# A decoder layer on one core: split rows of their own for the first expert block, unused matmuls in TensorE's waits, a fourth late gate, the first weight chunk in halves

## The chip, the core and the metric

The kernel runs on one core of a Trainium2 chip. The core has five engines, each with its own instruction stream in program order: TensorE (PE, matmuls; its weight loads stand in the trace as PEld), VectorE (DVE), ScalarE (ACT), GpSimd (POOL) and SyncE (SP, which here only issues DMAs). They wait for one another by semaphores. SBUF is the working memory, PSUM takes the results of matmuls, in eight banks. The metric is device time in microseconds for one execution; smaller is better.

## The reference

One decoder layer over 512 tokens of width 1024: a mixing block with three branches, then a mixture of 16 experts.

```python
h = rms_norm(x, norm_mix[l])
proj = h @ w_in[l]
(rq, rk, rv, rg, fq, fk, fv, ff, mq, g_ret, g_fox, g_mem) = jnp.split(proj, split_points, axis=-1)
...
merged = (jax.nn.sigmoid(g_ret) * y_ret + jax.nn.sigmoid(g_fox) * y_fox
          + jax.nn.sigmoid(g_mem) * y_mem)
x = x + merged @ w_out[l]
x = x + grouped_moe(rms_norm(x, norm_ffn[l]), router_w, router_bias, w_gate[l], w_up[l], w_down[l])

def grouped_moe(h, ...):       # a sigmoid router picks one group of four experts, then two experts in it
    ...
    for e in range(N_EXPERTS):
        a = jax.nn.silu(t @ w_gate[e]) * (t @ w_up[e])
        out = out + gates[:, e:e + 1] * (a @ w_down[e])
```

y_ret is a retention branch, y_fox a softmax attention with forget gates (16 heads), y_mem an attention into 256 memory tokens. All inputs and outputs are float32.

## The kernel before

**Split operands.** Each fp32 operand of the large products is split into a rounded part (hi, written by ScalarE as a copy to fp32r) and the rest (lo, written by VectorE as a subtraction); TensorE then makes three matmuls, hi·hi, hi·lo and lo·hi, for one product. Small products (statistics, transposes, one-hot gathers) run on plain fp32, where one matmul of the program leaves two records in the trace.

**Weight stream.** All weights of the mixing block come in `CHUNKS`, pieces of 128 x 1024 (512 KB) in the order in which they are used. SyncE loads them into a ring of `RAW` = 4, ScalarE (`split_hi`) and VectorE (`split_lo`) write them into a ring of `SPLIT` = 3, and `quarter(c, q)` on TensorE uses a chunk in four quarters of 6 matmuls of 128 x 512 each, 24 for a chunk. A slot in the split ring is free again when the chunk that was in it is used (`w_used`). Every engine runs through the same list of slots, four for a chunk; the table `STEPS` says after which slot the small steps (norms, attention scores, transposes) stand. On ScalarE and VectorE, `after_chunk` and the split of the chunk two further on come at the head of a chunk's slots.

**Start.** The first eight chunks are `fv`. Their left operand is x times a gain, split as `o_split` tile by tile from eight tiles of `xT`. SyncE issues two tiles of `xT` and one chunk in turn, four times. `squares_of_x` on ScalarE writes the hi parts of the eight tiles with the first three chunks' hi parts between them, then eight squares; GpSimd adds the squares up (lines 1682 and 1685, seven additions). In slot 13, after 84 matmuls, comes `x_stat` (lines 625 and 627): the mean square, a matmul on GpSimd's sum, for which TensorE waits. From it ScalarE and VectorE make the normalised input of the next chunks.

**Gates of the FoX branch.** `g_fox` has eight chunks. ScalarE evacuates each with a sigmoid into `gate`. The last pair of attention heads is still in work during the first of them, and its softmax needs another table of ScalarE. So the first `LATE_GATES` = 3 are only copied, and their sigmoids are made in front of that of the fourth, where the table is loaded once. VectorE's scaling of the probabilities (line 1403), ahead of the transposes of line 587, stands in VectorE's stream behind `split_lo` of the chunk two further on.

**Router.** At the end of the mixing block, `row_turn` and `row_logit` (lines 599 and 609) transpose the rows and make the router's logits, in matmuls of 128 and 16 columns. VectorE then ranks the experts (`sel_ready`), TensorE counts positions (line 761, `pos_done`), VectorE makes the one-hot matrix `in_first` of the tokens of the first block (`first_hot`, line 1546).

**Experts.** Tokens are packed into blocks of 128 of one expert; 16 blocks here. A block takes 12 chunks of weights (8 of gate and up, 4 of down), each in 6 matmuls (`use_chunk`, line 794), over a ring of 12 raw and `E_SPLIT` = 4 split slots; `expert_hi` and `expert_lo` (line 1487) write the split. The rows of block 0 come from a product of `h2` with `in_first` (line 768, 32 matmuls, in two halves: `first_half`), those of later blocks from a DMA gather by token number (`gather_rows`), then eight transposes (`turn_rows`, line 782) and a split (`split_rows`, `rows_lo`). Both kinds of rows were written into the same buffer `xe_split`. The gather needs the row numbers: `row_numbers` on TensorE (line 776) and `rows_i` on VectorE (line 1580). `lane_weights` (line 807) makes the router's weight of each row. After block 0's eight chunks of gate and up, `turn_rows` and `turn_hidden` follow and a loop over the other 15 blocks, with one pass of 72 matmuls of 128 x 512.

Of the kernel before, what the change touches and what calls it, by code (L numbers as in the profile page):

```python
# [28 lines left out]
ALU = mybir.AluOpType  # L29
# [26 lines left out]
LATE_GATES = 3  # L56
# [119 lines left out]
def mixing_and_experts(nc, dram):  # L176
    assert D == 1024 and S == 512 and M == 256
    ctx = ExitStack()
    with ctx:
# [80 lines left out]
        xe_split = o_flat[:, 0:2 * KT * P].rearrange("p (a k s) -> p a k s", a=2, k=KT)  # L260
        he_split = o_flat[:, 2 * KT * P:2 * (KT + FT) * P].rearrange("p (a f s) -> p a f s", a=2, f=FT)
# [52 lines left out]
        hi_ready, lo_ready = sem("hi_ready"), sem("lo_ready")  # L314
        w_used = sem("w_used")
# [48 lines left out]
        lane_w_ready, lane_w_done = sem("lane_w_ready"), sem("lane_w_done")  # L364
        cum_zero, id_ready = sem("cum_zero"), sem("id_ready")
# [142 lines left out]
        def _(pe):  # L508
            mm = nc.tensor.matmul

            def before_chunk(c):
                kind, i = CHUNKS[c]
                pe.wait_ge(lo_ready, c + 1)
# [25 lines left out]
            def quarter(c, q):  # L539
# [72 lines left out]

            for slot in range(last_slot):
# [140 lines left out]
            row_logit(1, TT - 1)  # L754
            pe.wait_ge(tab_r, 2)
# [7 lines left out]
            last.then_inc(pos_done, 1)  # L763
            pe.wait_ge(h2_ready, TT)
# [7 lines left out]

            def row_numbers():
                for j in range(2 * TT):
                    pe.wait_ge(hot_ready, j + 1)
                    last = mm(ps[:, 4, 0:IDX_COLS], lane_hot[:, j, :], block_ids[:, j, :], start=(j == 0), stop=(j == 2 * TT - 1))
                last.then_inc(rows_done, 1)
# [43 lines left out]
            pe.wait_ge(x_landed, 16)  # L821
            turn_rows()
# [20 lines left out]
        def _(act):  # L843
# [31 lines left out]
            def squares_of_x():  # L875
                act.wait_ge(gains_in, 16)
                for k in range(KT):
                    if k % 2 == 0:
                        act.wait_ge(x_in[k // 2], 16)
                    run(o_split[:, 0, k, :], xT[:, k, :], ACT.Copy, scale=gains[:, G_MIX + k:G_MIX + k + 1]).then_inc(u_hi, 1)  # L880
                    if k % 2 and k // 2 <= AHEAD:
# [292 lines left out]
            for k in range(FT, BLOCK_CHUNKS):  # L1174
                if k == FT + E_SPLIT:
                    for h in range(2):
                        act.wait_ge(first_half, h + 1)
                        run(xe_split[:, 0, 4 * h:4 * h + 4, :], ps[:, 2 + h, :].rearrange("p (k s) -> p k s", k=4),
# [30 lines left out]
        def _(dve):  # L1209
# [123 lines left out]

            link(nc.vector.memset(cst[:, 0:1], EPS))
            nc.vector.memset(cst[:, 1:2], 1.0).then_inc(cum_zero, 1)
            dve.wait_ge(gains_in, 16)
            for k in range(KT):
                dve.wait_ge(u_hi, k + 1)
                nc.vector.scalar_tensor_tensor(o_split[:, 1, k, :], xT[:, k, :], gains[:, G_MIX + k:G_MIX + k + 1],
                                               f(o_split[:, 0, k, :]), ALU.mult, ALU.subtract).then_inc(u_lo, 1)  # L1340
                if k % 2 and k // 2 < AHEAD:
# [148 lines left out]
            def first_rows_lo(h):  # L1490
                dve.wait_ge(first_hi, h + 1)
                V.tensor_tensor(xe_split[:, 1, 4 * h:4 * h + 4, :], ps[:, 2 + h, :].rearrange("p (k s) -> p k s", k=4),
                                f(xe_split[:, 0, 4 * h:4 * h + 4, :]), ALU.subtract).then_inc(first_lo, 1)
# [72 lines left out]
            first_rows_lo(0)  # L1566
            expert_lo(0, FT + 2, 2)
            first_rows_lo(1)

# [8 lines left out]
            expert_lo(0, FT + 3, 3)  # L1578
            dve.wait_ge(rows_done, 1)
            V.tensor_scalar(rows_i[:], ps[:, 4, 0:IDX_COLS], NO_ROW, None, ALU.add).then_inc(rows_ready, 1)  # L1580
# [285 lines left out]
```

## Time and profile before

| what | us |
|---|---|
| median of 3 runs (1248.17 to 1252.32) | 1251.67 |
| the profiled execution, own time | 1251.33 |
| its span, first to last instruction | 1249.5 |
| TensorE busy in the span | 1194.9 (96%) |
| VectorE, ScalarE, GpSimd busy | 739.3, 670.3, 322.6 |
| first matmul begins | 9.03 |
| 16 expert blocks, first chunk to last matmul | 942.2 to 1236.7 |
| mean granted clock of TensorE, share of full speed | 0.986 |

Times of rows are from the start of the span. The profile's granted clock is a share of 2.4 GHz: 1.00 is the level of 2.4 GHz, 0.50 that of 1.2 GHz, and a value between is a mean over a stretch with both. A row of the timeline merges neighbouring instructions of one kind: start, length, what, how often, and in brackets the idle time of the engine ahead of it and what ended it.

### The profile page before, as it was taken

To read this page: it belongs to the slowest core of one execution; us is meant where nothing else is said; L and a number is where in the kernel's file an instruction comes from. 1 tells how busy PE (TensorE), PEld (TensorE's weight loads), DVE (VectorE), ACT (ScalarE), POOL (GpSimd) and SP (SyncE) were. 2 spreads that over 40 slices of the span, in tenths; PEclk is the share of its full clock that TensorE was granted. 3 is DMA by queue.
4 is the path that set the end of the run, shared out by engine and by line. 5 is a ranking of instruction groups with operands and counts; after the bars stand their busy time and mean duration, and the time that the engine had idled before them with its cause. 6 is when DMAs were issued, how large, how long until landed. Compare 5 with 4: busy or idle time off the path is not lost.

```text
span 1249.5 us, 16581 instructions
## 1 busy us (share of the span) xinstructions
PE 1194.9 (96%) x5559; PEld 950.0 (76%) x5559; DVE 739.3 (59%) x1045; ACT 670.3 (54%) x1030; POOL 322.6 (26%) x278
## 2 busy tenths in 40 slices
PE   7999999989999999999999999999968999999995
PEld 5876666668888777778888777778857888888884
DVE  4756556532323465543555554345366999999994
ACT  5456666642122244344535445633254888888884
POOL 3066546300002254342104353000000222232221
PEclk9999999999999999999999999999969999999998
DMA  6221111113223222223224521124375999999992
GB/s 237 97 71 51 52 51 51 35 51 102 92 94 109 89 89 76 77 84 118 89 97 136 168 84 51 51 80 163 106 269 195 361 388 390 386 382 384 384 386 28
DMA packets 57081, 193.84 MB, mean 155 GB/s; under 512 B 9338, under 2 KB 10106, under 8 KB 56896
## 3 DMA queue, kind: packets, MB, share of 16 engines
q1 hardware_dynamic: 51648, 183.14, 40.3%
q0 software_dynamic: 5088, 9.74, 3.4%
q8 instruction: 35, 0.57, 0.2%
q10 hardware_dynamic: 288, 0.21, 0.1%
q14 instruction: 22, 0.18, 0.0%
HBM read 189.09 MB, written 12.58 MB: 161 GB/s over the span
## 4 chain that ended last, share of the span: by engine, by line
PE 87%; ACT 3%; DVE 3%; POOL 2%; issue 2%; DMA 2%; POOLq 0%; ACTq 0%; SPq 0%; DVEq 0%
PE ps L579 40%; PE ps L794 20%; PE ps L572 11%; PE ps L673 2%; ACT work L861 2%; PE ps L587 2%; PE ps L693 2%; PE ps L720 1%; PE ps L707 1%; PE ps L676 1%; PE ps L782 1%; PE ps L745 1%; PE ps L653 1%; PE ps L557 1%; PE ps L733 1%
## 5 line engine op out<-in xcount | busy, mean ns | idle before, releaser
L579 PE MATMUL ps<-h_split,w_split 128*128 128x512 f32 x1752 | 443.8, 404 | 0.0
L579 PEld LDWEIGHTS ps<-h_split,w_split 128*128 128x128 f32 x1752 | 325.0, 188 | 88.7 <-issue 23.4
L1223 DVE TENSOR_TENSOR w_split<-big,w_split 128x1024 fp32r<-128x1024 f32 x137 | 190.3, 1390 | 166.9 <-ACT w_split L861 165.9
L794 PE MATMUL ps<-h_split,o_split 128*128 128x512 f32 x1152 | 272.5, 394 | 6.2 <-DVE h_split L1487 4.8
L794 PEld LDWEIGHTS ps<-h_split,o_split 128*128 128x128 f32 x1152 | 214.7, 189 | 50.6 <-DVE h_split L1487 5.3
L861 ACT ACTIVATE h_split<-big 128x1024 fp32r<-128x1024 f32 (+1 forms) x200 | 206.5, 1044 | 67.8 <-PE ps L794 34.9
L1487 DVE TENSOR_TENSOR h_split<-big,h_split 128x1024 fp32r<-128x1024 f32 x192 | 229.1, 1221 | 18.5 <-ACT h_split L861 14.0
L861 ACT ACTIVATE w_split<-big 128x1024 fp32r<-128x1024 f32 x137 | 144.2, 1054 | 111.7 <-PE ps L579 57.2
L579 PE MATMUL ps<-o_split,w_split 128*128 128x512 f32 (+1 forms) x768 | 156.7, 363 | 1.1 <-DVE work L1294 0.9
L579 PEld LDWEIGHTS ps<-o_split,w_split 128*128 128x128 f32 x768 | 131.0, 188 | 23.8 <-issue 1.9
L861 ACT ACTIVATE work<-ps 128x512 f32<-128x512 f32 (+1 forms) x96 | 51.3, 540 | 122.8 <-PE ps L579 41.4
L1657 POOL TENSOR_TENSOR work<-work 128x512 f32<-128x512 f32 (+1 forms) x29 | 35.0, 1208 | 275.4 <-ACT work L861 275.4
L572 PE MATMUL ps<-w_split,h_split 128*128 128x512 f32 x336 | 77.7, 390 | 0.0
L572 PE MATMUL ps<-w_split,o_split 128*128 128x512 f32 x288 | 68.6, 399 | 9.2 <-DVE w_split L1223 9.0
L572 PEld LDWEIGHTS ps<-w_split,h_split 128*128 128x128 f32 x336 | 62.8, 188 | 12.9
L861 ACT ACTIVATE big<-ps 128x512 f32<-128x512 f32 (+3 forms) x102 | 46.1, 485 | 48.3 <-PE ps L579 31.5
L572 PEld LDWEIGHTS ps<-w_split,o_split 128*128 128x128 f32 x288 | 55.1, 193 | 21.1 <-DVE w_split L1223 9.6
L861 ACT ACTIVATE work<-work,stat 128x128 f32<-128x128 f32 (+3 forms) x64 | 35.6, 557 | 49.6 <-DVE stat L1390 38.8
L861 ACT ACTIVATE o_split<-ps 128x512 fp32r<-128x512 f32 x66 | 37.3, 592 | 43.0 <-PE ps L693 21.5
L1726 POOL COPY row_i<-rows_i 128x1 int32 (+1 forms) x16 | 5.7, 358 | 186.8 <-DVE rows_i L1580 164.1
L1745 POOL DMA_INDIRECT out_x<-work,out_i x15 | 24.0, 1598 | 94.6 <-ACT work L861 94.6
L1390 DVE CUSTOM_DVE_ANT_0 work<-ps,work 128x128 f32<-128x128 f32 (+3 forms) x64 | 28.7, 485 | 30.2 <-PE ps L676 30.2
(212 smaller groups left out, 1209.8 us busy)
## 6 DMA issues: line engine op xcount, KB each, us to landing
big<-in_experts SPq DMA_DIRECT2D x192, 512.0 KB, 6.6
big<-in_w SPq DMA_DIRECT2D x137, 512.0 KB, 3.3
big<-in_xT SPq DMA_DIRECT2D x4, 512.0 KB, 7.0
big<-in_x SPq DMA_DIRECT2D x1, 2048.0 KB, 7.9
out_x<-big SPq DMA_DIRECT2D x4, 512.0 KB, 4.0
h<-big SPq DMA_DIRECT2D x4, 512.0 KB, 7.3
work<-in_decay POOLq DMA_DIRECT2D x4, 256.0 KB, 3.0
big<-in_memT SPq DMA_DIRECT2D x1, 1024.0 KB, 5.6
```

The costliest lines, as they stand in the source:

```text
L572: last = mm(ps[:, bank, :], x[:, a, 2 * kp + kk, tt * P:(tt + 1) * P], w[:, kk * 512:(kk + 1) * 512], start=(kp == 0 and kk == 0 and n == ...
L579: last = mm(out, w[:, k * P:(k + 1) * P], x[:, a, k, :], start=(k == 0 and n == 0), stop=(k == KT - 1 and n == 2))
L587: last = nc.tensor.transpose(ps[:, TURN + n % 2, k * P:(k + 1) * P], (prob if n < soft["mem", 0] else mem_p)[:, n % 2, k * P:(k + 1) * P], ...
L673: mm(ps[:, SCORE + e, 0:P * (r + 1)], fox_q[rows, pair % 2, r * P:(r + 1) * P], fox_k[rows, pair % 2, 0:P * (r + 1)], start=True, stop=False)
L693: last = mm(ps[FOX_DIM * e:FOX_DIM * (e + 1), PV, k * P:], fv[:, k, head * FOX_DIM:(head + 1) * FOX_DIM], fox_pt[:, e, k, k * P:], start=( ...
L794: last = mm(ps[:, first_bank + half, :], x[:, a, kk, :], w[:, half * 512:(half + 1) * 512], start=(kk == 0 and n == 0), stop=(kk == depth ...
L861: return nc.scalar.activation(out, in_, func, **kw)
L1223: nc.vector.tensor_tensor(w_split[:, 1, c % SPLIT, :], raw[:, c % RAW, :], f(w_split[:, 0, c % SPLIT, :]), ALU.subtract).then_inc(lo_ready, 1)
L1390: nc.vector.tensor_tensor_reduce(logits[:, j % 2, 0:w], ps[:, SCORE + j % 2, 0:w], mask_w[:, S - w:S], 1.0, 3.0e38, ALU.add, ALU.min, stat ...
L1487: V.tensor_tensor(ew_split[:, 1, k % E_SPLIT, :], e_raw[slot], f(ew_split[:, 0, k % E_SPLIT, :]), ALU.subtract).then_inc(e_lo, 1)
L1657: link(tt_(t, v, r, ALU.mult))
L1745: nc.gpsimd.indirect_dma_start(dram["out"], row(out_i[:, 0:1], 0), y_rows, None, bounds_check=S - 1, oob_is_err=False, compute_op=ALU.add) ...
```

## The change

1. **First expert block.** The split rows of block 0 get a buffer of their own, `x_first`; `xe_split` holds gathered rows only. On TensorE `row_numbers` moves from behind block 0's second chunk to the middle of the one-hot product; `turn_rows` for block 1 moves from behind all eight chunks to behind the sixth; `lane_weights` moves from behind the sixth to the end. On VectorE the block table and `rows_i` come ahead of the split of block 0's rows and of two expert splits; the weights' arithmetic comes two expert splits later. On ScalarE `split_rows` comes ahead of the silu, on VectorE `rows_lo` ahead of `hidden(0)`, and the weights' copies behind it.
2. **Unused matmuls.** `keep_busy` issues matmuls whose result nobody reads: 7 of 256 columns at the start (on zeros), 28 of 128 columns ahead of the wait for `sel_ready`, 14 ahead of the wait for `first_hot`.
3. **Gates.** `LATE_GATES` goes from 3 to 4.
4. **Start.** The first chunk and the first two tiles of `xT` are loaded in halves, in turn, and split in halves; TensorE's first two quarters wait for the first half only.

```diff
-LATE_GATES = 3
+LATE_GATES = 4
...
+        x_first = o_flat[:, 4096:4096 + 2 * KT * P].rearrange("p (a k s) -> p a k s", a=2, k=KT)
...
+                if c == 0:
+                    sp.dma_start(raw[:, 0, 0:512], dram["w"][0][:, 0:512]).then_inc(w_half_in, 16)
+                    sp.dma_start(xT[:, 0, :], dram["xT"][:, 0, :]).then_inc(x_half_in, 16)
+                    sp.dma_start(raw[:, 0, 512:1024], dram["w"][0][:, 512:1024]).then_inc(landed[0], 16)
+                    sp.dma_start(xT[:, 1, :], dram["xT"][:, 1, :]).then_inc(x_in[0], 16)
+                    continue
...
-                pe.wait_ge(lo_ready, c + 1)
+                if c == 0:
+                    pe.wait_ge(half_lo, 1)
+                else:
+                    pe.wait_ge(lo_ready, c + 1)
...
+                if c == 0 and q == 2:
+                    pe.wait_ge(lo_ready, 1)
...
+            def keep_busy(bank, a, b, times):
+
+                for _ in range(times):
+                    mm(ps[:, bank, 0:b.shape[-1]], a, b, start=True, stop=True)
+
+            pe.wait_ge(idle_zero, 1)
+            keep_busy(7, fox_raw[:, 0, 0:P], fox_raw[:, 0, 0:2 * P], 7)
...
+            keep_busy(6, ident[:], ident[:], 28)
             pe.wait_ge(tab_r, 2)
             pe.wait_ge(sel_ready, 1)
...
+            keep_busy(6, ident[:], ident[:], 14)
             pe.wait_ge(h2_ready, TT)
             pe.wait_ge(first_hot, 1)
...
+                if k == 3:
+                    row_numbers()
...
-                use_chunk(0, FT + k, xe_split, k, KT, 0)
-                if k == 1:
-                    row_numbers()
+                use_chunk(0, FT + k, x_first, k, KT, 0)
                 if k == 5:
-                    lane_weights()
+                    pe.wait_ge(x_landed, 16)
+                    turn_rows()
+            lane_weights()
...
-            pe.wait_ge(x_landed, 16)
-            turn_rows()
             turn_hidden(0)
...
             def squares_of_x():
+                act.wait_ge(w_half_in, 16)
+                run(w_split[:, 0, 0, 0:512], raw[:, 0, 0:512], ACT.Copy).then_inc(half_hi, 1)
                 act.wait_ge(gains_in, 16)
                 for k in range(KT):
-                    if k % 2 == 0:
+                    if k == 0:
+                        act.wait_ge(x_half_in, 16)
+                    elif k == 1:
+                        act.wait_ge(landed[0], 16)
+                        run(w_split[:, 0, 0, 512:1024], raw[:, 0, 512:1024], ACT.Copy).then_inc(hi_ready, 1)
+                        act.wait_ge(x_in[0], 16)
+                    elif k % 2 == 0:
...
-            silu_gate(0, BLOCK_CHUNKS)
             act.wait_ge(xe_turned, 1)
             split_rows()
+            silu_gate(0, BLOCK_CHUNKS)
...
-                if k == FT + E_SPLIT:
+                if k == FT + E_SPLIT + 2:
                     dve.wait_ge(hot2_ready, 2)
...
+            dve.wait_ge(xe_hi, 1)
+            rows_lo()
+            hidden(0)
             dve.wait_ge(lane_w_done, 1)
```

TensorE, end of the router and block 0, before (line 609 is the last logits, 761 the positions, 768 the one-hot product, 794 expert chunks, 776 the row numbers, 807 the weights, 782 the gathered rows, 801 the hidden):

```order
L609 MATMUL ps<-work 128x16 x8
L761 MATMUL ps<-o_split 128x80 x5
L768 MATMUL ps<-work,big 128x128 x32
L794 MATMUL ps<-h_split,o_split 128x512 x12
L776 MATMUL ps<-w_split 128x24 x8
L794 MATMUL ps<-h_split,o_split 128x512 x24
L807 MATMUL ps<-w_split 128x48 x8
L794 MATMUL ps<-h_split,o_split 128x512 x12
...
L782 MATMUL ps<-ident,work 128x128 x8
L801 MATMUL ps<-ident,work 128x128 x4
```

and now, at the same place (the lines are those of the changed file; 630 is `keep_busy`):

```order
L623 MATMUL ps<-work 128x16 x8
L630 MATMUL ps<-ident 128x128 x28
L783 MATMUL ps<-o_split 128x80 x5
L630 MATMUL ps<-ident 128x128 x14
L797 MATMUL ps<-work,big 128x128 x16
L789 MATMUL ps<-w_split 128x24 x8
L797 MATMUL ps<-work,big 128x128 x16
L819 MATMUL ps<-h_split,o_split 128x512 x36
L807 MATMUL ps<-ident,work 128x128 x8
L819 MATMUL ps<-h_split,o_split 128x512 x12
L832 MATMUL ps<-w_split 128x48 x8
...
L826 MATMUL ps<-ident,work 128x128 x4
```

The row numbers (8 matmuls of 24 columns) now split the one-hot product, and the gathered rows are transposed two chunks earlier.

VectorE in the same place, before, from the one-hot lanes (1563) on (1492 splits the rows of block 0, 1487 an expert chunk, 1571 to 1576 make the block table, 1580 the row numbers):

```order
L1563 TENSOR_TENSOR w_split<-work 128x512 x2
L1492 TENSOR_TENSOR o_split<-ps,o_split 128x512
L1487 TENSOR_TENSOR h_split<-big,h_split 128x1024
L1492 TENSOR_TENSOR o_split<-ps,o_split 128x512
L1571 TENSOR_TENSOR work<-work 128x384
L1573 TENSOR_REDUCE work<-work 128x24
L1574 TENSOR_SCALAR work<-work 128x24
L1575 CAST blocks_i<-work 128x24
L1576 TENSOR_SCALAR blocks_i<-work 128x1
L1487 TENSOR_TENSOR h_split<-big,h_split 128x1024
L1580 TENSOR_SCALAR rows_i<-ps 128x24
```

and now:

```order
L1602 TENSOR_TENSOR w_split<-work 128x512 x2
L1606 TENSOR_TENSOR work<-work 128x384
L1608 TENSOR_REDUCE work<-work 128x24
L1609 TENSOR_SCALAR work<-work 128x24
L1610 CAST blocks_i<-work 128x24
L1611 TENSOR_SCALAR blocks_i<-work 128x1
L1614 TENSOR_SCALAR rows_i<-ps 128x24
L1531 TENSOR_TENSOR o_split<-ps,o_split 128x512
L1526 TENSOR_TENSOR h_split<-big,h_split 128x1024
L1531 TENSOR_TENSOR o_split<-ps,o_split 128x512
L1526 TENSOR_TENSOR h_split<-big,h_split 128x1024
```

The table and the row numbers moved ahead of four splits.

ScalarE at the fourth FoX gate, before (`big<-ps 128x3x128` takes over transposed probabilities, `big<-big` are late sigmoids, `big<-ps 128x512` is a gate's own, `w_split` a chunk's hi part):

```order
L861 ACTIVATE big<-ps 128x3x128 x2
L861 ACT_TABLE_LOAD
L861 ACTIVATE big<-big 128x512 x3
L861 ACTIVATE big<-ps 128x512
L861 ACTIVATE w_split<-big 128x1024
L861 ACTIVATE big<-ps 128x4x128 x2
L861 ACTIVATE o_split<-ps 128x512
```

and now:

```order
L884 ACTIVATE big<-ps 128x3x128 x2
L884 ACTIVATE big<-ps 128x512
L884 ACTIVATE w_split<-big 128x1024
L884 ACTIVATE big<-ps 128x4x128 x2
L884 ACTIVATE o_split<-ps 128x512
L884 ACT_TABLE_LOAD
L884 ACTIVATE big<-big 128x512 x4
L884 ACTIVATE big<-ps 128x512
L884 ACTIVATE w_split<-big 128x1024
```

The table load and the late sigmoids moved one chunk back, behind the last transposed probabilities.

## Rows read from the trace of the kernel before

**Rows 1.** Page, part 4: chain that ended last, shares by engine.
```profile
PE 87%; ACT 3%; DVE 3%; POOL 2%; issue 2%; DMA 2%; POOLq 0%; ACTq 0%; SPq 0%; DVEq 0%
```

**Rows 2.** TensorE's waits: line <- waited for: us in total, times, longest.
```profile
PE ps L572 <- DVE w_split L1223: 9.0, 1, 9.0
PE ps L761 <- DVE o_split L1514: 6.9, 1, 6.9
PE ps L587 <- DVE work L1403: 6.4, 5, 4.4
```

**Rows 3.** Timeline, 0 to 35 us: start, length, engine, line, what, count, idle before.
```profile
5.11 1.33 ACT L861 ACTIVATE o_split<-big,gains 128x512 fp32r<-128x512 f32 x2 [2.17 <-DMA gains<-in_gains]
...
9.03 21.30 PE L572 MATMUL ps<-w_split,o_split 128*128 128x512 f32 x84 [9.03 <-DVE w_split L1223]
...
17.76 10.06 POOL L1685 TENSOR_TENSOR work<-work 128x512 f32<-128x512 f32 x6
...
17.91 2.22 DVE L1223 TENSOR_TENSOR w_split<-big,w_split 128x1024 fp32r<-128x1024 f32 x1 [1.46 <-ACT w_split L861]
...
28.79 1.23 DVE L1223 TENSOR_TENSOR w_split<-big,w_split 128x1024 fp32r<-128x1024 f32 x1 [3.55 <-ACT w_split L861]
...
30.16 1.02 PE L625 MATMUL ps<-work,avg 128*128 128x512 f32 x2
```

**Rows 4.** GpSimd's six additions of line 1685: shortest, median, longest in ns.
```profile
L1685 POOL TENSOR_TENSOR work<-work x6: 1288/1294/2094, 17.8 to 26.5; 128x512 f32<-128x512 f32 x6
```

**Rows 5.** Timeline, 245 to 300 us: ScalarE and TensorE at the fourth gate.
```profile
266.61 1.28 ACT L861 ACT_TABLE_LOAD   x1
...
269.96 1.04 ACT L861 ACTIVATE w_split<-big 128x1024 fp32r<-128x1024 f32 x1
...
273.00 1.94 PE L587 MATMUL ps<-ident,work 128*128 128x128 f32 x8 [4.43 <-DVE work L1403]
```

**Rows 6.** Busy time by stretch there: stretch, engines busy (count), granted clock, DMA.
```profile
273.00:276.81 3.81, 3.81 (x15) 3.11 (x15) 0.45 (x1) 1.20 (x2) 0.00 (x0) 0.60 0.39 138
```

**Rows 7.** Timeline of TensorE, 905 to 985 us: router to the loop's first pass.
```profile
926.09 1.26 PE L761 MATMUL ps<-o_split 128*128 128x80 f32 x5 [6.93 <-DVE o_split L1514]
...
932.25 10.22 PE L768 MATMUL ps<-work,big 128*128 128x128 f32 x64 [4.91 <-DVE work L1546]
...
957.63 1.09 PE L782 MATMUL ps<-ident,work 128*128 128x128 f32 x8 [0.59 <-DMA work<-h,row_i]
...
962.36 12.62 PE L794 MATMUL ps<-h_split,o_split 128*128 128x512 f32 x48 [3.19 <-DVE h_split L1487]
```

**Rows 8.** Busy time by stretch, 935 to 975 us, with the granted clock.
```profile
935.00:938.00 3.00, 3.00 (x16) 3.00 (x16) 2.69 (x6) 0.00 (x0) 0.00 (x0) 0.50 0.50 195
938.00:942.20 4.20, 4.20 (x39) 4.20 (x38) 1.82 (x2) 0.60 (x1) 0.00 (x0) 0.98 0.00 1
...
962.40:975.00 12.60, 12.60 (x50) 10.30 (x51) 11.49 (x11) 10.08 (x12) 0.56 (x1) 0.88 0.91 298
```

**Rows 9.** Timeline of VectorE and ScalarE, 936 to 958 us.
```profile
936.61 1.29 DVE L1563 TENSOR_TENSOR w_split<-work 128x512 fp32r<-128x512 f32 x2
...
943.75 0.55 DVE L1571 TENSOR_TENSOR work<-work 128x384 f32<-128x384 f32 x1
...
945.35 0.15 DVE L1576 TENSOR_SCALAR blocks_i<-work 128x1 int32<-128x1 f32 x1
...
946.55 0.17 DVE L1580 TENSOR_SCALAR rows_i<-ps 128x24 int32<-128x24 f32 x1
...
949.02 4.63 DVE L1487 TENSOR_TENSOR h_split<-big,h_split 128x1024 fp32r<-128x1024 f32 x4
...
957.08 0.60 ACT L861 ACTIVATE work<-ps 128x512 f32<-128x512 f32 x1 [7.10 <-PE ps L794]
```

**Rows 10.** Chain that ended last, in order of time: the first gather's DMA.
```profile
948.85 8.74 DMA work<-h,row_i
```

**Rows 11.** Busy time by stretch: one pass of the expert loop, TensorE first, VectorE third.
```profile
982.00:999.70 17.70, 17.70 (x86) 14.74 (x85) 16.56 (x17) 15.28 (x19) 4.66 (x5) 1.00 1.01 363
```

More of the change, by code:

```diff
@@ L763, in _, with row_numbers @@
             last.then_inc(pos_done, 1)
+            def row_numbers():
+                for j in range(2 * TT):
+                    pe.wait_ge(hot_ready, j + 1)
+                    last = mm(ps[:, 4, 0:IDX_COLS], lane_hot[:, j, :], block_ids[:, j, :], start=(j == 0), stop=(j == 2 * TT - 1))
+                last.then_inc(rows_done, 1)
+            keep_busy(6, ident[:], ident[:], 14)
             pe.wait_ge(h2_ready, TT)
@@ L771, in _ @@
                     last.then_inc(first_half, 1)
[L773 to L777, printed above, removed]
+                if k == 3:
+                    row_numbers()
             def turn_rows():
@@ L875, in squares_of_x @@
             def squares_of_x():
+                act.wait_ge(w_half_in, 16)
+                run(w_split[:, 0, 0, 0:512], raw[:, 0, 0:512], ACT.Copy).then_inc(half_hi, 1)
                 act.wait_ge(gains_in, 16)
                 for k in range(KT):
-                    if k % 2 == 0:
+                    if k == 0:
[5 more added lines that the diff above has]
+                    elif k % 2 == 0:
                         act.wait_ge(x_in[k // 2], 16)
                     run(o_split[:, 0, k, :], xT[:, k, :], ACT.Copy, scale=gains[:, G_MIX + k:G_MIX + k + 1]).then_inc(u_hi, 1)
-                    if k % 2 and k // 2 <= AHEAD:
+                    if k % 2 and 0 < k // 2 <= AHEAD:
                         split_hi(k // 2)
@@ L1177, in _ @@
                         act.wait_ge(first_half, h + 1)
-                        run(xe_split[:, 0, 4 * h:4 * h + 4, :], ps[:, 2 + h, :].rearrange("p (k s) -> p k s", k=4),
+                        run(x_first[:, 0, 4 * h:4 * h + 4, :], ps[:, 2 + h, :].rearrange("p (k s) -> p k s", k=4),
                             ACT.Copy).then_inc(first_hi, 1)
@@ L1332, in lo_part @@
                                         ALU.subtract).then_inc(o_lo, 1)
+            nc.vector.memset(fox_raw[:, 0, 0:2 * P], 0.0).then_inc(idle_zero, 1)
             link(nc.vector.memset(cst[:, 0:1], EPS))
             nc.vector.memset(cst[:, 1:2], 1.0).then_inc(cum_zero, 1)
+            dve.wait_ge(half_hi, 1)
+            nc.vector.tensor_tensor(w_split[:, 1, 0, 0:512], raw[:, 0, 0:512], f(w_split[:, 0, 0, 0:512]),
+                                    ALU.subtract).then_inc(half_lo, 1)
             dve.wait_ge(gains_in, 16)
             for k in range(KT):
+                if k == 1:
+                    dve.wait_ge(hi_ready, 1)
+                    nc.vector.tensor_tensor(w_split[:, 1, 0, 512:1024], raw[:, 0, 512:1024],
+                                            f(w_split[:, 0, 0, 512:1024]), ALU.subtract).then_inc(lo_ready, 1)
                 dve.wait_ge(u_hi, k + 1)
@@ L1340, in _ @@
                                                f(o_split[:, 0, k, :]), ALU.mult, ALU.subtract).then_inc(u_lo, 1)
-                if k % 2 and k // 2 < AHEAD:
+                if k % 2 and 0 < k // 2 < AHEAD:
                     split_lo(k // 2)
@@ L1577, in _ @@
                             ALU.add).then_inc(blocks_ready, 1)
-            expert_lo(0, FT + 3, 3)
             dve.wait_ge(rows_done, 1)
             V.tensor_scalar(rows_i[:], ps[:, 4, 0:IDX_COLS], NO_ROW, None, ALU.add).then_inc(rows_ready, 1)
+            first_rows_lo(0)
+            expert_lo(0, FT + 2, 2)
+            first_rows_lo(1)
+            expert_lo(0, FT + 3, 3)
             V.tensor_tensor(by_token(hot2[:, 0]), by_token(t64a), low.unsqueeze(2).to_broadcast([P, TT, N_EXPERTS]),
@@ L1622, in _ @@
             dve.sem_inc(w_lane_ready, 1)
-            hidden(0)
-            dve.wait_ge(xe_hi, 1)
-            rows_lo()
             with dve.Fori(0, turns) as turn:
```

9 lines of the change are left out of this document (4 added, 5 removed).

## The prediction

> **What bounds the kernel now.** I read the page's chain first: TensorE carries 87% of it [rows 1], so a change counts by how much sooner TensorE gets through. Next came TensorE's own waits [rows 2]; the three longest are the three places that the change touches: 9.0 us before the first matmul, 6.9 us on the router's ranking, 4.4 us on a softmax scaling. Last I read the timelines round these places [rows 3, 5, 7, 9], and the stretches for the granted clock [rows 6, 8], since TensorE's idle time costs twice here: once itself, and once more where the clock is at 0.50 afterwards. In the expert loop TensorE is busy for all of a pass, 17.70 of 17.70 us, at 1.00 [rows 11], so the loop's 15 passes simply follow their start. The sum is made against the profiled execution, 1251.33 us (span 1249.5 and 1.83 around it); it lies 0.34 us under the median of 1251.67.
>
> **Start: first chunk in halves, 7 unused matmuls.** Before, ScalarE begins on two tiles of x at 5.11, when the gains land, and the first matmul is at 9.03 [rows 3]. With halves, one tile's hi part (1.33 / 2, about 0.7) and its lo part on VectorE, taken as about as long again with hops, give 6.7 for the first matmul, 2.3 sooner; if the halves land no sooner than the whole, the gain is 0. The 84 matmuls took 21.30 us [rows 3], and the clock may spare up to some 2 us of this: at the loop's rate of 12.62 x 0.88 / 48 = 0.231 us each [rows 7, 8] they take 19.4. TensorE then arrives at x_stat between 26.1 (at full clock) and 28.0, where it arrived at about 30.2.
>
> But x_stat also waits for GpSimd's sum, whose additions run from 17.76 to 27.82 [rows 3]. They start when the last x tiles have landed and been split, which the halves don't move: the same bytes come first. So the sum becomes the wait, and with it most of the clock's gain and part of the earlier start are hidden. It may even end later. One of VectorE's chunk splits beside the additions took 2.22 us [rows 3], the one after them, at 28.79, 1.23; and the slowest addition took 2.09 where the median is 1.29 [rows 4]. The split at 28.79 waits for the third chunk to be used, which now happens at about 6.7 + 72 x 0.231 = 23.3; it falls among the additions and costs them one more 2.09 - 1.29 = 0.8. The sum ends at 28.65, x_stat begins at 28.7 instead of 30.16. **Term: 1.45 us**, bounds 0 and 2.3 (sum as before, 27.85). The 7 unused matmuls end before the first needed one even at half clock by the records of line 768, 7 x 2 x 2 x 0.19 = 5.3 us from about 1 us on, so they cost nothing.
>
> The Trainium skill, SBUF — State Buffer, "Who interferes with whom", says that a VectorE instruction with two inputs in SBUF contends with a GpSimd instruction that reads SBUF, and that one blocks for the whole of the other. By that rule the extra split costs the sum most of a split, about 1.2, and the start would gain 1.05; with no contention it would gain 2.3. The longest addition (2.09) agrees that one is held, for less than a whole split.
>
> **A fourth late gate.** Before, the table load begins at 266.61, three late sigmoids and the gate's own follow, and ScalarE reaches the next chunk's hi part at 269.96 [rows 5]. VectorE's lo part and, behind it, the softmax scaling follow, and TensorE's transposes start at 273.00 after 4.43 us of waiting. Now one copy stands there; table and sigmoids took 269.96 - 266.61 = 3.35, a copy about 0.5 (four evacuations and sigmoids fit into 2.07 us behind the table load), so everything comes 2.85 sooner. TensorE was ready at 268.57; it still waits 1.6 us. Behind the long wait the granted clock was 0.60 over 3.81 us [rows 6]; at 1.00 the same work takes 3.81 x 0.60 = 2.3, which is 1.5 less. I take it that 1.6 us of waiting, behind full work, doesn't bring the clock down. **Term: 2.85 + 1.5 = 4.35 us**, bounds 2.85 (the clock falls as before) and 4.4. What the table, four late sigmoids and the gate's own now delay is the gate after: 1.28 + 5 x 0.52 = 3.9 us of ScalarE behind `o_split`, while TensorE works 24 x 0.231 = 5.5 us on the next gate's chunk; only after that does it need this gate's PSUM bank, and the next hi part a chunk later still. Some 1 us of cover is left; without it the cost is what ScalarE is late, up to 1 us.
>
> **Router and block 0.** First the 28 unused matmuls, 56 records. TensorE is free at 926.09 - 6.93 = 919.16 [rows 7]. At full clock a record of this shape takes 4.20 / 39 = 0.108, at half 3.00 / 16 = 0.19 [rows 8], so they take 6.0 to 10.5 us in a gap of 6.9. The clock is low here: after its wait at line 768 it stayed at 0.50 for some 5.8 us (932.25 to 938); over the first 12.6 us of the loop 0.88 means some 3.0 us at half [rows 8]. By the first they take 30 records at half and 26 at full, 8.5 us; by the second 16 and 40, 7.3. I take the middle: 1.0 us late on `sel_ready`. This is 0 at best and 3.6 at worst. The counting matmuls (1.26 us at 0.50 [rows 7]) then take half. Net, `first_hot` comes 0.4 later, at 932.5 in old time. The 14 take 3.0 at full clock in a gap of 4.9.
>
> The Trainium skill, TensorE: Matmul & The Clock Gate, "The mechanism" (row and column tiling), says that matmuls begin and end strictly in program order. It speaks against this edit: with it the unused matmuls that outlast the gap delay the needed ones by the 1.0; could the needed ones pass, the sum would be 1.0 better. No row shows a matmul passing another.
>
> From there by steps, in old time. Lanes (5.8 us after `first_hot`) are ready at 938.3; the table (943.75 to 945.50, 1.75 [rows 9]) at 940.1; the row numbers at 940.3, where they were at 946.7. The one-hot product runs at full clock: half of 64 records x 0.108 = 3.45 until 936.1, a wait for the lanes, 8 small matmuls (about 0.9) until 939.1, the other half until 942.6, against 942.2 before. Then eight chunks of 6 x 0.231 = 1.39 and the transposes (1.09 [rows 7]) make 12.2, until 954.8, if nothing waits. VectorE's splits of chunks 4 to 7 (4.63 / 4 = 1.16 to 1.23 each, with 2.3 of weights' arithmetic between, 946.7 to 949.02 [rows 9]) are done by about 952, a chunk ahead. The gather took 8.74 us [rows 10], beside the next expert's weight loads; now it leaves at 940.3 + 2.2 = 942.5 and lands, if it takes as long, by 951.2; TensorE asks at 942.6 + 6 x 1.39 = 950.9. Nearly hidden; each microsecond later costs one. At the end come the silu (0.60), a hi part (1.04), a lo part (1.23) and hops, about 3.1: `split_rows` and `rows_lo` are done under chunks 6 and 7. The loop starts at 957.9, not 962.36: 4.45. Its first 12.6 us ran at 0.88 behind a wait of 3.19; that wait is now about 1 us, so 12.6 x 0.12 = 1.5 comes on top. **Term: 6.0 us**, bounds 1.5 (all 28 at half, the clock falls again) and 7.2 (no overrun).
>
> **Sum:** 1.45 + 4.35 + 6.0 = 11.8; 1251.33 - 11.8 = **1239.5 us**. The loop and the tail are unchanged.
>
> **Rivals.**
> (a) The shortened waits still bring the clock down. For it: the wait of 3.19 did, and the 4.43; against: both are longer than what is left (about 2.5 at x_stat, 1 before the loop). The start's 1.45 and the loop's 1.5 are lost: 1242.5.
> (b) The 28 unused matmuls run at half clock throughout and become the router's bound: 3.6 late, nothing gained at line 761, and part of the one-hot product at half. The third term falls to 2.5: 1243.0.
> (c) The gather is the new wait: if it lands at 957.6 as before, chunks 6 and 7 and the 3.1 us follow the transposes, and the loop starts at 964.6, 2.2 later than before. With the clock's 1.5 the third term is -0.7: 1246.2. Against: it leaves 6 us sooner.
> (d) The gates don't do what they say: the scaling is held by something else and TensorE still waits to 273: 1243.9.
> (e) Slower. VectorE becomes the loop's bound. It is busy 16.56 of 17.70 us of a pass [rows 11], 12 splits of 1.16 to 1.23 in it. The loop now starts right behind its first split at full clock, without the slow first pass that lets VectorE get ahead. Were splits held by GpSimd as at 17.91, to 1.45 on average, a pass would cost 12 x 0.23 - 1.14 = 1.6 more, 24 us in 15 passes: 1263.5. It decides from 1.32 per split (no gain below), and outweighs all gains at 1.38. Against: with GpSimd busy 4.66 of 17.70 no slow split shows in the loop.
>
> **Numbers.** The forecast has 0.58, (a) 0.15, (b) 0.10, (c) 0.07, (d) 0.05, (e) 0.05. About 0.3% (3.75 us) is what a measurement of this kernel can tell from no change. Faster by more is everything but (e) and the part of (c) that meets another loss: 0.89; the same 0.06; slower 0.05. Low end: start 2.3, gates 4.4, experts 7.2 sum to 13.9, 1237.4, and the three runs spread by 4 us, so 1236.5. High end: start 0 with (b) or (a) with a late gather, 1245.0.
>
> **What would show it.** Right: first matmul near 6.7; TensorE waiting for GpSimd's sum before x_stat, to about 28.7; a wait of 1.6 us at the scaling with the clock at 1.00 behind it; unused matmuls that end 1 us after `sel_ready`; block 0's first chunk no sooner behind the last logits than before, but the loop's first chunk 4 to 5 us sooner, at 1.00 from the start. Wrong: the sum's end under 28; a clock of 0.5 behind the gates' wait or in the loop's first pass; line 782's successor waiting on the gather's DMA; passes longer than 17.7 us.

## The result and the profile after

The changed kernel took 1244.39 us (median of 7 runs, 1243.71 to 1245.89) beside 1251.83 for the kernel before (7 runs). By the medians it is 7.4 us faster; the ratio over all runs is 0.9946, 95% interval 0.9935 to 0.9958. The forecast was 1239.5 us. The profiled execution took 1244.16 us with a span of 1242.3. The same landmarks in both traces show where the time went.

| first matmul of | before, us | after, us | so far gained |
|---|---|---|---|
| the first chunk (needed) | 9.03 | 7.04 | 1.99 |
| `x_stat` | 30.16 | 29.27 | 0.89 |
| the second statistics step, behind 60 us | 64.59 | 67.01 | -2.42 |
| the 72 behind the softmax scaling | 279.11 | 277.32 | 1.79 |
| the last 16 of the logits | 916.62 | 914.83 | 1.79 |
| the positions | 926.09 | 924.48 | 1.61 |
| the one-hot product | 932.25 | 930.12 | 2.13 |
| the expert loop | 962.36 | 955.23 | 7.13 |

**The start.** TensorE's timeline after; it answers to [rows 3].

```profile
4.75 2.06 PE L630 MATMUL ps<-work 128*128 128x256 f32 x6
7.04 19.29 PE L586 MATMUL ps<-w_split,o_split 128*128 128x512 f32 x84 [0.22 <-DVE o_split L1378]
29.27 1.47 PE L646 MATMUL ps<-work,avg 128*128 128x512 f32 x2 [2.94 <-POOL work L1723]
30.54 1.71 PE L648 MATMUL ps<-avg,work 128*128 128x2 f32 x8
```

The first matmul comes 2 us sooner and the 84 take 19.29 instead of 21.30 us, so TensorE is done 4 us sooner; then it waits 2.94 us for GpSimd's sum. Line 1723 is line 1685 of before, so its row answers to [rows 4].

```profile
L1723 POOL TENSOR_TENSOR work<-work x6: 1292/1678/2173, 18.2 to 27.1; 128x512 f32<-128x512 f32 x6
```

The median went from 1294 to 1678 ns, since three of the six additions are now long ones instead of two (2.17, 2.07, 2.06 us). One split more falls beside them: the last two, back to back, took 2.27 us each on average, where an undisturbed one takes 1.22. The first, which began before the addition beside it, took no longer than that; the addition, 0.20 us behind it, did.

```profile
18.22 2.17 POOL L1723 TENSOR_TENSOR work<-work 128x512 f32<-128x512 f32 x1
```
```profile
18.02 1.23 DVE L1254 TENSOR_TENSOR w_split<-big,w_split 128x1024 fp32r<-128x1024 f32 x1 [1.10 <-ACT w_split L884]
23.48 4.53 DVE L1254 TENSOR_TENSOR w_split<-big,w_split 128x1024 fp32r<-128x1024 f32 x2 [4.23 <-ACT w_split L884]
```

Behind the wait stands what the forecast left out: stretches after, with the granted clock in the third column from the end.

```profile
31.00:33.00 2.00, 2.00 (x8) 1.90 (x9) 0.00 (x0) 0.72 (x2) 0.00 (x0) 0.50 0.00 0
33.00:36.00 3.00, 3.00 (x8) 2.32 (x8) 1.22 (x5) 2.00 (x6) 0.00 (x0) 0.50 0.00 0
36.00:40.00 4.00, 4.00 (x17) 3.23 (x16) 3.76 (x7) 2.22 (x3) 0.00 (x0) 0.91 0.00 0
```

TensorE is busy throughout, at half the clock; in the kernel before, the stretch from 30 to 36 us has 1.00. The lead of 0.89 us at `x_stat` becomes a lag of 2.42: the new start costs time.

**The gates.** Timeline of ScalarE and TensorE after, and the stretch; they answer to [rows 5] and [rows 6].

```profile
272.47 1.22 PE L601 MATMUL ps<-ident,work 128*128 128x128 f32 x8 [1.46 <-DVE work L1442]
```
```profile
278.05 1.28 ACT L884 ACT_TABLE_LOAD   x1
279.35 2.19 ACT L884 ACTIVATE big<-big 128x512 f32<-128x512 f32 x4
```
```profile
272.47:276.30 3.83, 3.83 (x26) 2.67 (x28) 0.44 (x1) 1.19 (x2) 0.00 (x0) 1.00 0.42 137
```

The wait fell from 4.43 to 1.46 us, and the clock behind it is 1.00 instead of 0.60. The four late sigmoids now stand behind the table load at 278.05, and TensorE waits for none of them.

**The router and the first block.** TensorE's timeline after; it answers to [rows 7].

```profile
914.83 1.92 PE L623 MATMUL ps<-work 128*128 128x16 f32 x16
916.60 8.13 PE L630 MATMUL ps<-ident 128*128 128x128 f32 x56
924.48 0.73 PE L783 MATMUL ps<-o_split 128*128 128x80 f32 x5
925.04 3.37 PE L630 MATMUL ps<-ident 128*128 128x128 f32 x28
930.12 3.81 PE L797 MATMUL ps<-work,big 128*128 128x128 f32 x32 [1.71 <-DVE work L1585]
935.22 1.22 PE L789 MATMUL ps<-w_split 128*128 128x24 f32 x8 [1.29 <-DVE w_split L1602]
936.29 3.82 PE L797 MATMUL ps<-work,big 128*128 128x128 f32 x32
...
948.15 1.03 PE L807 MATMUL ps<-ident,work 128*128 128x128 f32 x8
...
955.23 12.57 PE L819 MATMUL ps<-h_split,o_split 128*128 128x512 f32 x48 [1.23 <-DVE h_split L1526]
```

The 56 records of the 28 unused matmuls begin where the logits end, at about 916.75. `sel_ready` came 6.93 us behind that point [rows 7], so about 923.7; the positions, which wait for both, begin 0.8 later. The row numbers now leave GpSimd as a gather at 940.26 and not at 948.85 [rows 10]:

```profile
937.35 0.17 DVE L1614 TENSOR_SCALAR rows_i<-ps 128x24 int32<-128x24 f32 x1
```
```profile
940.26 1.11 POOL L1757 DMA_INDIRECT work<-h,row_i  x1 [0.96 <-POOL row_i L1764]
```

The turning of its rows at 948.15 waits for nothing. But the wait ahead of the loop, shortened from 3.19 to 1.23 us, is followed by a clock as low as before: the first 48 matmuls take 12.57 us where [rows 7] has 12.62.

```profile
955.20:958.00 2.80, 2.77 (x7) 2.22 (x8) 2.80 (x3) 1.64 (x3) 0.00 (x0) 0.50 0.60 181
```

The loop itself is what it was; a pass, beside [rows 11]:

```profile
974.87:992.57 17.70, 17.70 (x85) 14.73 (x84) 16.57 (x17) 15.28 (x19) 3.94 (x5) 1.00 1.01 357
```

### The profile page after: what moved, and what is told of

It reads as the page before. It is cut to its first block, busy times and chain, and to the rows that moved or that the text cites. A ratio compares the mean times of both kernels' runs of the same rounds, so it can differ in the third digit from the quotient of the medians.

```text
span 1242.3 us, 16785 instructions
## 1 busy us (share of the span) xinstructions
PE 1207.7 (97%) x5657; PEld 961.1 (77%) x5657; DVE 740.1 (60%) x1047; ACT 671.5 (54%) x1032; POOL 325.0 (26%) x278
## 4 chain that ended last, share of the span: by engine, by line
PE 87%; POOL 3%; ACT 3%; DVE 3%; issue 2%; DMA 1%; SPq 0%; ACTq 0%; POOLq 0%; DVEq 0%
PE ps L593 40%; PE ps L819 21%; PE ps L586 9%; PE ps L694 2%; ACT work L884 2%; PE ps L714 2%; PE ps L601 1%; PE ps L741 1%; PE ps L728 1%; PE ps L697 1%; PE ps L766 1%; PE ps L807 1%; PE ps L674 1%; PE ps L571 1%; PE ps L754 1%
## 5 line engine op out<-in xcount | busy, mean ns | idle before, releaser
L884 ACT ACTIVATE w_split<-big 128x1024 fp32r<-128x1024 f32 (+1 forms) x138 | 144.5, 1048 | 108.2 <-PE ps L593 57.2
L1429 DVE CUSTOM_DVE_ANT_0 work<-ps,work 128x128 f32<-128x128 f32 (+3 forms) x64 | 28.7, 485 | 30.3 <-PE ps L697 30.3
```

Source lines behind the costliest of these rows:

```text
L884: return nc.scalar.activation(out, in_, func, **kw)
L1429: nc.vector.tensor_tensor_reduce(logits[:, j % 2, 0:w], ps[:, SCORE + j % 2, 0:w], mask_w[:, S - w:S], 1.0, 3.0e38, ALU.add, ALU.min, stat ...
```

## The experiments

Theory: the second cost of a wait, the low clock behind it, came with the new wait at `x_stat` and stayed where a wait was merely shortened; it went away at the gates alone. Rivals: the start lost its gain to something else (the halved DMAs, or the contention of VectorE and GpSimd); the unused matmuls pay by themselves. The kernel before took 1251.1, 1250.91 and 1251.28 us (medians of 11, 11 and 9 runs) beside the three sets; each ratio is to the one beside it.

**The start undone** (no halves, none of the 7; gates and experts as changed):

```diff
-                pe.wait_ge(half_lo, 1)
...
-            pe.wait_ge(idle_zero, 1)
-            keep_busy(7, fox_raw[:, 0, 0:P], fox_raw[:, 0, 0:2 * P], 7)
...
-            dve.wait_ge(half_hi, 1)
```

> The changed kernel with its start undone (no halves, no 7 unused matmuls). If the start costs time, as the two traces say (every landmark after 60 us 2.4 us later than before), it is about 2.4 us faster than the changed kernel, 1242.0, and x_stat stands at 30.2 again with the clock at 1.00 behind it. If the start only hides its gain and the trace's 2.4 us come from elsewhere, it is within 0.5 us of the changed kernel, 1244.4.

Measured: 1242.5 us, ratio 0.9934 (0.9921 to 0.9946). Its trace has no wait at `x_stat`, and full clock behind:

```profile
9.30 20.74 PE L575 MATMUL ps<-w_split,o_split 128*128 128x512 f32 x84 [9.30 <-DVE w_split L1233]
29.88 1.02 PE L633 MATMUL ps<-work,avg 128*128 128x512 f32 x2
```
```profile
31.00:33.00 2.00, 2.00 (x13) 1.76 (x13) 0.00 (x0) 1.25 (x3) 0.00 (x0) 1.00 0.60 225
```

With the first matmul 2.3 us later, the gates' transposes come 2.7 sooner (269.75 against 272.47). The interval overlaps that of the full change, so the times alone don't tell the start's sign; by the traces it costs 2.7 us until the router. At the loop 1.1 of this is left (954.11 against 955.23), since the logits' last 16 took 2.30 us here and 1.92 there, and the 28 unused matmuls 9.37 and 8.13.

**The 7 unused matmuls left out, halves kept:**

```diff
-            pe.wait_ge(idle_zero, 1)
-            keep_busy(7, fox_raw[:, 0, 0:P], fox_raw[:, 0, 0:2 * P], 7)
```

> The changed kernel without the 7 unused matmuls at the start; the halves stay. Theory of the clock at x_stat: TensorE starts at about 7.0 at half clock, arrives at x_stat at about 28.3, waits under 1 us for the sum, and the clock stays up: landmarks after 60 us 3.3 us sooner than in the changed kernel, time 1241.0 to 1242.6. Rival, that the 7 are needed because a full clock at the first matmul is worth its 2 us: 1246.4.

Measured: 1240.12 us, 0.9929 (0.9913 to 0.9945), a little under the range expected; four of the six runs lie between 1239.4 and 1240.3, two at 1244.5. The mean granted clock is 0.995 in the four and 0.990 and 0.992 in the two; the trace is of one of the four. In it the 84 matmuls take 22.06 us from 7.05 on, `x_stat` is at 28.98 without a wait, and the clock behind it is 1.00; the gates' transposes start at 268.97, 3.5 us sooner than in the full change.

```profile
28.98 1.10 PE L644 MATMUL ps<-work,avg 128*128 128x512 f32 x2
```
```profile
268.97 1.22 PE L601 MATMUL ps<-ident,work 128*128 128x128 f32 x8 [1.46 <-DVE work L1440]
```

So the halves are good, and the 7, which shorten the 84 to 19.29 us, only made TensorE early for a sum that is late. That they do so by the clock is not shown: the profile's granted clock reads 1.00 from 7 to 9 us with them and without.

**12 unused matmuls ahead of `x_stat`'s wait** (nothing needed moves; the wait is filled):

```diff
+                keep_busy(7, fox_raw[:, 0, 0:P], fox_raw[:, 0, 0:P], 12)
                 pe.wait_ge(x_sum, KT)
```

> The changed kernel with 12 more unused matmuls of 128 columns directly ahead of x_stat's wait for GpSimd's sum, about 2.6 us in a wait of 2.9. Theory: the cost of the start is the clock that falls behind that wait. Then x_stat begins at 29.3 as in the changed kernel, the clock stays at 1.00 over 30 to 36 us, landmarks are about 1 us earlier than before and the time is 1241.0 (3.4 less). Rival: the cost is the later sum itself (contention, later x tiles); then nothing changes, 1244.4, or it gets worse by what the matmuls overrun.

Measured: 1242.63 us, 0.9931 (0.9918 to 0.9944); 1241.0 was expected.

```profile
26.12 2.84 PE L630 MATMUL ps<-work 128*128 128x128 f32 x24
29.16 1.12 PE L647 MATMUL ps<-work,avg 128*128 128x512 f32 x2 [0.20 <-POOL work L1724]
```
```profile
30.00:36.00 6.00, 6.00 (x31) 5.01 (x30) 2.32 (x7) 4.34 (x10) 0.00 (x0) 1.00 0.10 36
```
```profile
269.15 1.22 PE L601 MATMUL ps<-ident,work 128*128 128x128 f32 x8 [1.46 <-DVE work L1443]
```

`x_stat` starts where it did (29.16 against 29.27) and the clock stays at 1.00, so the transposes of the gates come at 269.15, 3.3 us sooner. Little but the clock differs up to there, so this prices it: about 3.3 us. The halved loads and the contended sum are the same in both. Only half of it reached the loop (953.60, 1.6 sooner): behind the wait for the lanes, the second half of the one-hot product took 5.45 us instead of 3.82, the clock being 0.74 from 935 to 940.

**`x_stat` two slots later in TensorE's order**, so that needed matmuls stand in the wait:

```diff
-    put(13, "x_stat", 0)
+    put(15, "x_stat", 0)
```

> The changed kernel with x_stat two quarters later (12 matmuls of the chunk ahead of it), so TensorE comes to it at about 29.1, when the sum is done. Theory of the clock: no wait, no fall, and needed work in the gap; then VectorE's chain from x_stat to the first fq chunk, which had 1.3 us to spare before, is the next limit: landmarks 2.4 us earlier than before, time 1239.5 to 1240.7. If the sum's lateness were the cost by itself, x_stat would still begin at 29.3 and the time would be 1243 to 1244.

Measured: 1240.61 us, 0.9916 (0.9903 to 0.9929).

```profile
6.93 22.01 PE L586 MATMUL ps<-w_split,o_split 128*128 128x512 f32 x96
29.36 1.10 PE L646 MATMUL ps<-work,avg 128*128 128x512 f32 x2 [0.42 <-POOL work L1723]
```

The transposes of the gates start at 266.69: 5.8 us sooner than in the full change, the wait and the clock together. Against the kernel before the 72 matmuls behind them start 7.6 sooner (271.54 for 279.11); less the gates' 4.2 that is 3.4 us for the start, more than the 1.45 forecast. The loop starts 4.2 sooner, for here too the second half of the one-hot product took 5.44 us.

**The fourth late gate alone**, in the kernel before:

```diff
-LATE_GATES = 3
+LATE_GATES = 4
```

> The kernel before with the fourth late gate alone. Forecast term 4.35 (2.85 of wait, 1.5 of clock): 1247.3 to 1247.5, with a wait of 1.6 us at the scaling and the clock at 1.00 behind it. If the clock falls all the same: 2.85, 1248.8. If the scaling is held by something else: 1251.7.

Measured: 1246.2 us, 0.9964 (0.9950 to 0.9977), 4.9 us less than the kernel before. The wait is 1.46, the clock 1.00, and the 72 matmuls start at 274.62 instead of 279.11, 4.49 us sooner. Of this 0.21 was there at the second statistics step already (64.38 against 64.59), so the gate gives 4.28. The time is 1.1 us under the lowest expected, and the gate doesn't explain that: the later stretches differ too (the one-hot product took 9.12 us for 10.22, the loop's first 48 matmuls 13.87 for 12.62).

**The new order of the first block alone**, in the kernel before, without halves, unused matmuls or the fourth gate:

```diff
+                if k == 3:
+                    row_numbers()
-                use_chunk(0, FT + k, xe_split, k, KT, 0)
+                use_chunk(0, FT + k, x_first, k, KT, 0)
...
+                    pe.wait_ge(x_landed, 16)
+                    turn_rows()
+            lane_weights()
```

> Only the new order of the first expert block (its own split rows, row numbers ahead of the fourth chunk, the gather's rows turned behind the sixth, silu last): no halves, no 7, 28 or 14 unused matmuls, three late gates. From the traces with the new order the loop's first chunk stands 25.1 us behind the one-hot product's first matmul, where it stood 30.1 before: 4 to 5 us less than before, 1246 to 1247.5, with the logits and positions at the times of before. The rival, that part of the third term came from the unused matmuls and the order alone is worth 2 to 3 us, gives 1248 to 1249.

Measured: 1247.09 us, 0.9964 (0.9950 to 0.9977): 4.2 us. From the one-hot product's first matmul to the loop's it is 25.5 us (932.52 to 958.03) where it was 30.1. So the order alone gives 4.6 us, nearly the whole gain of the third term.

**The router's 28 and 14 unused matmuls left out:**

```diff
-            keep_busy(6, ident[:], ident[:], 28)
...
-            keep_busy(6, ident[:], ident[:], 14)
```

> The changed kernel without the 28 and the 14 unused matmuls of the router. Theory: they pay a little, since the clock is up for the one-hot product, but the 28 outlast the wait. Without them the counting matmuls begin 0.9 us sooner, at 0.50; the one-hot product's first half takes about 6.2 instead of 3.8 us, beside VectorE's lanes (5.8 us), so only about 0.8 us of net loss is left: 1245.2. Rival, that they carry the block's gain: 3 us slower, 1247.5. Rival, that they only cost: up to 1 us faster, 1243.4.

Measured: 1243.23 us, 0.9935 (0.9922 to 0.9948); with them 0.9946 (0.9935 to 0.9958). That is not the 1245.2 expected but near the 1243.4 of the rival that they only cost, though the intervals overlap.

```profile
923.87 1.26 PE L782 MATMUL ps<-o_split 128*128 128x80 f32 x5 [6.93 <-DVE o_split L1551]
930.03 5.34 PE L795 MATMUL ps<-work,big 128*128 128x128 f32 x32 [4.90 <-DVE work L1583]
935.13 1.22 PE L788 MATMUL ps<-w_split 128*128 128x24 f32 x8
936.20 3.82 PE L795 MATMUL ps<-work,big 128*128 128x128 f32 x32
...
955.14 11.19 PE L817 MATMUL ps<-h_split,o_split 128*128 128x512 f32 x48 [1.23 <-DVE h_split L1524]
```

The first half of the one-hot product runs at half clock, but until the lanes are there at 935.1, where TensorE otherwise waits: the row numbers start as in the full change (935.22). What the unused matmuls raised, the next wait hid. In this run the clock also held through the 1.23 us ahead of the loop, so the 48 took 11.19.

**3 and 5 unused matmuls ahead of the loop**, in its two last waits:

```diff
             lane_weights()
+            keep_busy(6, ident[:], ident[:], 3)
...
             turn_hidden(0)
+            keep_busy(6, ident[:], ident[:], 5)
```

> The changed kernel with 3 unused matmuls behind lane_weights and 5 behind turn_hidden(0), in the two short waits ahead of the expert loop (0.6 and 1.2 us). Theory: the clock falls there in all runs so far and the first pass loses about 1.4 us; filled, the first pass runs at 1.00: 1243.0. Rival: the clock falls all the same, since the small matmuls round it don't hold it up: 1244.4, or later by what the 5 overrun.

Measured: 1242.92 us, 0.9940 (0.9927 to 0.9953). The first 48 take 11.22 us at 1.00 instead of 12.57: 1.35 us of the 1.5 that the forecast had put down to the clock. In the traces without this filling the 48 took 12.49 us or more, but for one with 11.19; in the four with it they took 11.18 to 11.22. In the profiled run (1244.57, above the median) the second half of the one-hot product took 5.45, which took it back.

**All waits filled:** `x_stat` at slot 15, 24 instead of 28, 6 in the lanes' wait, 3 and 5 ahead of the loop:

```diff
-    put(13, "x_stat", 0)
+    put(15, "x_stat", 0)
...
-            keep_busy(6, ident[:], ident[:], 28)
+            keep_busy(6, ident[:], ident[:], 24)
...
+                    keep_busy(6, ident[:], ident[:], 6)
...
+            keep_busy(6, ident[:], ident[:], 3)
...
+            keep_busy(6, ident[:], ident[:], 5)
```

> The changed kernel with x_stat two quarters later, 24 instead of 28 unused matmuls ahead of the positions, 6 more in the wait for the lanes (in the middle of the one-hot product), and 3 and 5 ahead of the loop. If every loss that is left is the clock behind a short wait: start 5.8, router 0.9, loop 1.4 against the changed kernel's trace, 1236.3. If the clock falls in some of these places all the same: 1238 to 1240.6.

Measured: **1237.77 us** (1237.23 to 1237.9), 0.9896 (0.9882 to 0.9911), the fastest of all: 6.6 us under the full change by the medians, some 6 by the two ratios. It lies between the two forecasts, 1236.3 and 1238 to 1240.6.

```profile
925.40 3.81 PE L797 MATMUL ps<-work,big 128*128 128x128 f32 x32 [1.72 <-DVE work L1588]
929.04 1.50 PE L630 MATMUL ps<-ident 128*128 128x128 f32 x12
930.50 1.22 PE L789 MATMUL ps<-w_split 128*128 128x24 f32 x8
931.57 3.82 PE L797 MATMUL ps<-work,big 128*128 128x128 f32 x32
...
950.49 11.22 PE L820 MATMUL ps<-h_split,o_split 128*128 128x512 f32 x48
```

From 920 on, the clock is 1.00 in every stretch. The 24 still outlast `sel_ready`: 8.36 us, much of it at half clock (0.56 from 910 to 915).

**The same without the router's 24, 14 and 6:**

```diff
-            keep_busy(6, ident[:], ident[:], 24)
...
-            keep_busy(6, ident[:], ident[:], 14)
...
-                    keep_busy(6, ident[:], ident[:], 6)
```

> The combination before this one (statistics two slots later; unused matmuls behind sel_ready, in the lanes' wait and ahead of the loop; 1237.8 us) without the 24, the 14 and the 6 unused matmuls of the router, so only the 3 and 5 ahead of the loop stay. If unused matmuls behind the last logits only cost where they outlast TensorE's wait, as leaving them out alone showed (positions 0.6 us sooner in the trace), the positions start at about 918.9 instead of 919.75, the one-hot product's first half runs at 0.50 (5.3 us instead of 3.8) and ends when the lanes come, and the time is 1236.9 to 1237.5. The rival: they keep the clock up for the second half of the one-hot product and the first chunk; without them that half takes 5.4 instead of 3.8 and the time is 1238.5 to 1239.5.

Measured: 1239.41 us, 0.9900 (0.9884 to 0.9915): outside the 1236.9 to 1237.5 that I expected, in the rival's range, but not by the rival's mechanism.

```profile
925.63 6.14 PE L795 MATMUL ps<-work,big 128*128 128x128 f32 x32 [4.89 <-DVE work L1585]
931.53 1.04 PE L788 MATMUL ps<-w_split 128*128 128x24 f32 x8
932.42 3.82 PE L795 MATMUL ps<-work,big 128*128 128x128 f32 x32
```

The second half took 3.82, not 5.4; it was the first half that ran at half clock for longer (6.14) and outlasted the lanes, so the loop begins at 951.34, 0.85 later. The intervals overlap, and whether the router's unused matmuls pay stays open: about 1 us against them in one pair, about 1 for them in the other.

**The combination without the 7 at the start:**

```diff
-            pe.wait_ge(idle_zero, 1)
-            keep_busy(7, fox_raw[:, 0, 0:P], fox_raw[:, 0, 0:2 * P], 7)
```

> The combination (statistics two slots later; 24 in place of 28, 6 in the lanes' wait, 3 and 5 ahead of the loop) without the 7 unused matmuls at the start. If the clock that the 7 raise is worth about 1 us once x_stat waits for nothing but TensorE, the time is 1238.5 to 1239, with the 84 matmuls in about 22 instead of 21 us. The rival: x_stat ends no later without them since the sum sets its end, and the wait ahead of it shrinks to none, so the time stays at 1237.8 (1237.3 to 1238.3).

Measured: 1238.36 us, 0.9898 (0.9883 to 0.9913). `x_stat` comes 1.67 later (31.27) and the gates' transposes 1.64 later (268.56), as the first theory has it; the time lies between its range and the rival's. But the loop starts only 0.11 later (950.60), since here the 24 unused matmuls took 7.23 us and not 8.36, and the logits' last 16 took 1.92 and not 2.42. With `x_stat` moved, the 7 are worth 1.6 us until the router, and its clock decides how much of that arrives.

## Why the prediction was wrong

The time, 1244.39, lies inside the range (1236.5 to 1245.0), near its high end, and the sign is right; the forecast is 4.9 us off. In the profiled times, 4.66 us are missing, and the terms say where.

- **The start, the step that failed.** It reads: the sum becomes the wait, "x_stat begins at 28.7 instead of 30.16", term 1.45, bounds 0 and 2.3. Nearly everything up to there came about: first matmul 7.04 for 6.7, the 84 in 19.29 for 19.4, one more contended addition. The additions, taken as unmoved, began 0.46 later (18.22 for 17.76), and `x_stat` with them, at 29.27. But a wait of 2.94 us was put where none had been, and the step priced what TensorE gained by it and not the clock behind it. That costs 3.3 us (12 unused matmuls in the wait gave them back), so the term is -2.42: a miss of 3.9, of which 0.6 is the later `x_stat` and 3.3 the clock. Its lower bound excluded a loss for no reason. Rival (a) named the mechanism and priced it at the lost 1.45; yet [rows 6] showed that a low clock takes time of its own: 1.5 us in 3.81 there.
- **The gates** came out as worked: 4.21 us between the two landmarks (1.79 and -2.42) for 4.35, with the wait at 1.46 for 1.6, the clock at 1.00 and the cover whole. Alone they gave 4.28.
- **The logits' last 16 matmuls** took 2.54 us in the trace of before and 1.92 after: 0.6 us that no part of the change explains. The same 16 took 1.92 to 2.99 us in the variants.
- **The experts:** the loop starts 4.7 us sooner, counted from the logits' end, for 4.45 forecast, with the unused matmuls 0.8 late for 1.0 and the gather hidden. The order alone gave 4.6 in its trace. The 1.5 us of clock in the first pass are missing: 0.05 came. This is the other half of the same error: "that wait is now about 1 us, so 1.5 comes on top" takes it that a wait of 1.23 us leaves the clock up. Filled, the wait did give 1.35.

By the terms: -2.42 + 4.21 + 0.62 + 4.72 + 0.05 is 7.18 us, of 7.17 between the profiled executions.

So of the rivals (a) happened, at both places: ahead of the loop at its price (1.45 us for 1.5), at the start at more than twice (3.9 for 1.45). (b) did not: the 56 records took 8.13 us, a mixture of both rates. (c) did not: the rows are turned without a wait. (d) did not. Nor did (e): a pass takes 17.70 us as before.

On contention, the Trainium skill, SBUF — State Buffer, section "Summary: rules for kernel authors", has the second of the two to issue blocked until the first is through. The rows nearly agree: the addition at 18.22 took 0.88 us over its 1.29 when 1.03 of the split was left; the first of the two later splits, begun at 23.48 with 1.23 us of an addition left, took 1.09 over its 1.22; the next addition, at 24.86, took 0.78 over with 0.93 of that split left. Each time it was the second that was held, for about 0.15 us less than what was left of the first. The prediction's "for less than a whole split" is this remainder. The Trainium skill, TensorE: Matmul & The Clock Gate, section "The mechanism", says that matmuls begin and end in program order; the positions did begin only when the unused matmuls were through, 0.8 us after what they wait for.

## What to carry to other kernels

When an early part is made faster, look for the next thing that TensorE then waits for, and price a new wait twice: the wait itself, and the busy time at half clock that may follow it (here 2.9 us and 3.3 us). Needed work moved into the wait (`x_stat` two slots later) gained 5.8 us at the gates, unused matmuls in it 3.3. In these runs unused matmuls gained where they ended with the wait; where they outlasted it they delayed the needed ones, and where another wait came next it hid what they had raised. Judge each part at its own place in the trace: here a part that cost 2.4 us hid in a change that was faster.

## What was not expected of the hardware

The same wait left the clock up in one run and down in another. Behind the 1.23 us ahead of the loop, the 48 matmuls took 12.57 us in the full change, 12.78 without the 7, and 11.19 without the router's unused matmuls. Behind the 1.29 us for the lanes, the second half of the one-hot product took 3.82 us in the full change and 5.44 or 5.45 in three of the variants. Behind the gates' 1.46 us the granted clock was 1.00 in each trace where I read it. And the clock fell without any long wait: in the full change it was 1.00 from 914.8 to 916.6 and 0.65 from 916.6 to 919, with TensorE busy in both and 0.25 us as its longest wait from 905 on. There, behind the narrow matmuls of the logits, the same 56 records took 6.50 us without the 7 and 9.37 with the start undone. What tells these apart these runs don't show. At the lanes and ahead of the loop, filling or removing the wait made the result the same in each trace where that was done.
